# Selections issued in pairs, and the finishing of a window's rows placed behind the first expert's gates

## The diff under test

Three edits. `NEXT_AT` and `OWN_AT` now name pairs: selections (0,1), (2,3), (4,5), (6,7) stand together, before parts 86, 88, 90, 92 (before: one each before 86 to 93) and before parts 0, 2, 6, 10 (before: 0 and 1 before part 0, then one each before 2, 4, 6, 8, 10, 12). In a window that selects its own tokens and is not the first (window 3), ACT does `spread` and `normalise` after expert 0's tanh and copy, and DVE does `row_scale` and, in layer 1, the four normalising instructions (now `finish_rows`) after expert 0's gates. The adding, the statistics and the variance stay where they were, and so do windows 1 and 2.

```diff
@@ -76,8 +76,8 @@
 PAIRS = KD // 2
 SLOT_GT_AT = PARTS_CHUNK * 4
 TURN_ACT_AT = {GU_END[0] + 6: 0, **{GU_END[e] + 4: e for e in range(1, NE)}}
-NEXT_AT = {GU_END[NE - 1] + 6 + q: q for q in range(PAIRS)}
-OWN_AT = {0: (0, 1), **{2 * q - 2: (q,) for q in range(2, PAIRS)}}
+NEXT_AT = {GU_END[NE - 1] + 6 + q: (q, q + 1) for q in range(0, PAIRS, 2)}
+OWN_AT = {0: (0, 1), **{2 * q - 2: (q, q + 1) for q in range(2, PAIRS, 2)}}
 FIRST_GATES_AT = 5
 OVER_AT = 7
 PLACES_AT = 24
@@ -870,8 +870,9 @@
                         if own:
                             even_rows(w, 4)
                             even_rows(w, 6)
-                        spread(w)
-                        normalise(w, rows_ready[l])
+                        else:
+                            spread(w)
+                            normalise(w, rows_ready[l])
                     eng.wait_ge(act_turned[l], w * (NE + 1) + 1)
                     eng.activation(spread_to[0:ES, :, :], ps[0:ES, 7, 0:NE * W].rearrange("p (e s) -> p e s", e=NE),
                                    ACT.Copy).then_inc(act_ready[l], 1)
@@ -879,6 +880,9 @@
                         eng.wait_ge(parts_used, seq * PARTS_WIN + (parts0 + GU_END[e]))
                         eng.activation(th[0:ES, :], ps[0:ES, e % 2, :], ACT.Tanh, scale=0.5)
                         eng.activation(up[0:ES, :], ps[ES:2 * ES, e % 2, :], ACT.Copy).then_inc(th_ready[l], 1)
+                        if own and e == 0:
+                            spread(w)
+                            normalise(w, rows_ready[l])
                         eng.wait_ge(act_turned[l], w * (NE + 1) + (e + 2))
                         eng.activation(act[:, e % 2, :], ps[:, 6 + e % 2, 0:KF * W], ACT.Copy).then_inc(act_ready[l], 1)
                         if e == 0 and first:
@@ -1240,10 +1244,10 @@
                                     eng.wait_ge(act_ready[l], w * (NE + 1) + (r - 1))
                                 select_rows(w, r)
                         if ahead and i in NEXT_AT:
-                            r = NEXT_AT[i]
-                            if r < 2:
-                                eng.wait_ge(act_ready[l], w * (NE + 1) + (4 + r))
-                            select_rows(w + 1, r)
+                            for r in NEXT_AT[i]:
+                                if r < 2:
+                                    eng.wait_ge(act_ready[l], w * (NE + 1) + (4 + r))
+                                select_rows(w + 1, r)
                         if i % PARTS_CHUNK == 0:
                             if in_spare:
                                 eng.wait_ge(spare_in, 16 * l + 16)
@@ -1828,6 +1832,14 @@
                     if h == 1:
                         ins.then_inc(done_sem, 1)
 
+                def finish_rows(done):
+                    row_scale(done)
+                    if l == 1:
+                        for h in range(2):
+                            row_affine(h)
+                        for h in range(2):
+                            row_finish(done, h, rows_ready[l])
+
                 def window(w, first=False, own=False, ahead=False):
                     seq = w if l == 0 else w + dve_extra[0]
                     lk = SelfOrder(eng, vmoe[l])
@@ -1862,16 +1874,14 @@
                             row_stats(w, b)
                         row_var(w)
                         put_to(w)
-                        row_scale(w)
-                        if l == 1:
-                            for h in range(2):
-                                row_affine(h)
-                            for h in range(2):
-                                row_finish(w, h, rows_ready[l])
+                        if not own:
+                            finish_rows(w)
                     for e in range(NE):
                         eng.wait_ge(th_ready[l], w * NE + (e + 1))
                         lk(STT(th[0:ES, :], th[0:ES, :], 1.0, ps[0:ES, e % 2, :], ALU.add, ALU.mult))
                         TT_(th[0:ES, :], th[0:ES, :], up[0:ES, :], ALU.mult).then_inc(gated[l], 1)
+                        if own and e == 0:
+                            finish_rows(w)
                         if e == 0:
                             if first:
                                 eng.wait_ge(slots_full, 3 * l + 3)
```

## The computation

```python
def hier_moe(x, wg, bg, we, be, w_gate_up, w_down):     # 4 groups of 4 experts
    ...
    gsel = jnp.argmax(lg, axis=-1)                      # one group per token
    ...
    topv, topi = lax.top_k(le_sel, MOE_TOP_K)           # two experts of the group
    ...
    hu = jnp.einsum('td,edf->tef', xt, w_gate_up)       # 2048 -> 2 x 512 per expert
    hg, hv = jnp.split(hu, 2, axis=-1)
    act = jax.nn.silu(hg) * hv * gates[..., None].astype(x.dtype)
    out = jnp.einsum('tef,efd->td', act, w_down)        # 512 -> 2048
# around it: x = layer_norm(ALPHA * x + ffn, g, b)
```

## Baseline

| what | us |
|---|---|
| three runs | 1447.3, 1452.7, 1453.26; median 1452.7 |
| the profiled execution | 1448.16 |
| its span in the profile | 1446.1 |
| expert part of layer 0 (first selection to last down) | 389.6 to 869.7 |
| expert part of layer 1 | 950.0 to 1429.9 |

### One profiled run, no edit

How to read it: one execution, slowest core, us unless ns; L and a number is a source line. 1 busy time by engine, 2 the same in 40 slices (tenths; PEclk the granted TensorE clock), 3 DMA queues, 4 the chain that set the end, 5 groups by cost and what they waited for, 6 DMA issues and landing times.

```text
span 1446.1 us, 20719 instructions
## 1 busy us (share of the span) xinstructions
PE 1371.0 (95%) x9012; PEld 757.6 (52%) x9012; DVE 522.7 (36%) x1081; ACT 365.6 (25%) x564; POOL 28.8 (2%) x38
## 2 busy tenths in 40 slices
PE   8999999999899999999898998899999999889895
PEld 8999999999643333343233336653343233224231
DVE  6877887643332021022002118624133013102303
ACT  5667666332310120021012003321021012001101
POOL 0000001000000000000000000000000000000000
PEclk9999999999899999999999999999999999999998
DMA  9775453844599999999999988689999999999993
GB/s 305 229 226 175 152 169 104 277 155 165 203 378 392 427 388 430 427 427 428 427 426 428 426 345 318 220 281 377 426 427 428 427 427 427 426 426 428 426 428 125
DMA packets 94566, 489.03 MB, mean 338 GB/s; under 512 B 8408, under 2 KB 64664, under 8 KB 67320
## 3 DMA queue, kind: packets, MB, share of 16 engines
q1 hardware_dynamic: 89536, 468.61, 81.4%
q10 hardware_dynamic: 2266, 10.27, 2.3%
q0 software_dynamic: 2672, 8.82, 1.6%
HBM read 481.95 MB, written 16.04 MB: 344 GB/s over the span
## 4 chain that ended last, share of the span: by engine, by line
PE 76%; DMA 15%; DVE 5%; ACT 2%; issue 2%; DVEq 0%; POOL 0%; SPq 0%; ACTq 0%; POOLq 0%
PE ps L1260 22%; PE ps L1281 21%; DMA ring<-in_moe_w_down 13%; PE ps L1179 5%; PE ps L1028 5%; PE ps L1030 5%; PE ps L1029 5%; PE ps L1116 2%; PE ps L1118 2%; PE ps L1117 2%; PE ps L1203 2%; PE ps L1344 1%; DMA ring<-in_lru_w_in 1%; ACT xtok L668 1%; DVE xsel L1979 1%
## 5 line engine op out<-in xcount | busy, mean ns | idle before, releaser
L1260 PE MATMUL ps<-ring,xsel 128*64 128x512 f32 x2016 | 455.0, 600 | 16.8 <-DMA ring<-in_moe_w_gate_up 15.8
L1281 PE MATMUL ps<-ring,work 128*32 128x512 f32 x3072 | 346.2, 595 | 9.9 <-DMA ring<-in_moe_w_down 9.9
L1260 PEld LDWEIGHTS ps<-ring,xsel 128*64 128x64 f32 x2016 | 138.2, 137 | 298.9 <-issue 264.0
L1281 PEld LDWEIGHTS ps<-ring,work 128*32 128x32 f32 x3072 | 91.6, 109 | 221.4 <-issue 201.4
L1873 DVE SCALAR_TENSOR_TENSOR arena<-arena,ps 64x512 f32<-64x512 f32 x32 | 21.7, 678 | 479.5 <-ACT work L881 479.5
L1028 PE MATMUL ps<-operands,whi 128*128 128x288 f32 x512 | 152.6, 298 | 0.9 <-DVE ring_lo L1429 0.9
L1030 PE MATMUL ps<-operands,ring_lo 128*128 128x288 f32 x512 | 152.2, 297 | 0.0
L1029 PE MATMUL ps<-ring_lo,whi 128*128 128x288 f32 x512 | 151.5, 296 | 0.0
L1419 DVE TENSOR_TENSOR ring_lo<-ring,whi 128x1024 fp32r<-128x1024 f32 x96 | 115.9, 1222 | 58.9 <-ACT whi L684 58.6
L684 ACT ACTIVATE whi<-ring 128x1024 fp32r<-128x1024 f32 x96 | 100.6, 1058 | 129.0 <-PE ps L1030 71.1
L880 ACT ACTIVATE arena<-ps 64x512 f32<-64x512 f32 x32 | 18.9, 589 | 385.9 <-PE ps L1260 385.9
(11 more groups left out here) (360 smaller groups left out, 1170.7 us busy)
## 6 DMA issues: line engine op xcount, KB each, us to landing
ring<-in_moe_w_gate_up SPq DMA_DIRECT2D x126, 2048.0 KB, 18.8
ring<-in_moe_w_down SPq DMA_DIRECT2D x64, 2048.0 KB, 19.1
ring<-in_lru_w_in SPq DMA_DIRECT2D x15, 2048.0 KB, 10.2
ring<-in_lru_w_out SPq DMA_DIRECT2D x8, 2048.0 KB, 11.9
x_rows<-xtok ACTq DMA_DIRECT2D x4, 1024.0 KB, 3.9
xtok<-in_moe_w_gate_up SPq DMA_DIRECT2D x2, 2048.0 KB, 13.7
ring<-in_pool_w SPq DMA_DIRECT2D x4, 1024.0 KB, 13.5
xtok<-in_x_prompt SPq DMA_DIRECT2D x2, 1024.0 KB, 7.8
```

The costliest lines, as they stand in the source:

```text
L1260: last = mm(ps[half * ES:(half + 1) * ES, e % 2, :], xsel[:, k, e * ES:(e + 1) * ES], wt[:, half * 512:(half + 1) * 512], start=(k == 0), ...
L1281: last = mm(ps[rows:rows + QB, 2 + r, :], act[:, e % 2, f * W + slots0:f * W + slots0 + QB], wt[:, d * 512:(d + 1) * 512], start=start, st ...
```

## A guess before measuring

PE and the weight stream were taken as nearly equally long, so savings count only at stream holes or within chunk slack. -2.67 - 0.95 = -3.6 from the level 1450.4 gave 1447 us, range 1440 to 1454.

## Timing with the edit

Change in run time: -0.55%.

Measured beside the kernel before on one chip, the changed kernel took **1443.19 us** (median of 4 executions, 1441.36 to 1445.93) against 1452.98 (4 executions): a ratio of 0.9945, 95% interval 0.9926 to 0.9965. Two later comparisons gave 0.9958 (0.9944 to 0.9973) and 0.9970 (0.9959 to 0.9981). The prediction was 1447 in a range of 1440 to 1454, by a gain of 3.6 us. The time is in the range, which says little by itself: the range is 14 us wide, and the 1450.4 that the prediction took as the level of the kernel before lies in it too. What counts is the gain. The three ratios make it 4 to 8 us, about 0.5%; the medians of the first comparison are 9.8 apart, but stand on four executions each. So the two outcomes "within 0.5%" (0.78) and "faster by more" (0.16) can't be told apart here: one of three comparisons lies over the bound and two lie inside it.

The account below looks back on a forecast made before the run.

Parts of the forecast that it names:

- within 0.5%: Whole kernel: the time changes by no more than 7.3 us either way; chance 0.78.
- faster by more: Whole kernel: a gain of more than 0.5%, from the full return of waits or the runs' own spread; chance 0.16.
- What bounds the kernel: Expert parts: PE and the weight stream are nearly equally long; PE savings count only at stream holes or within chunk slack.
- Window 3, layer 0, -0.95: Of 8.1 us saved on PE there, only c20's slack of 0.95 reaches the end; the rest becomes waits for chunks.
- Window 0 and 1, layer 0, -2.67: The stream's two holes in window 0 wait for PE, so earlier free slots move the whole stream 2.67 us earlier.
- the pair, 0.24: Selections: each pair formed saves 2 x 1.24 - 2.24 = 0.24 us on PE.
- Layer 1, 0: Layer 1: 6.5 us saved on PE in window 3, but 0 reaches the end; bounds 0 and -1.8.
- the slack is about 0: Layer 1, window 3: c20 landed at about 1408.2 and PE began it at 1407.8, without waiting.
- The waits return in full: Rival, both layers: PE is the bound, all savings add to 19.0 us, level 1431; chance 0.10, in full or mostly.
- The later slot counts: Rival: window 0's holes stay and c7's issue 1.0 later costs in both layers, +1.1 us, level 1451.5; slower, 0.12.
- Does not do what it says: Rival: statistics still come last, `turn_act` goes on waiting, only pairs and window 0 remain, -2.7 us; chance 0.06.
- The signs of being wrong: Window 3 without chunk waits, landings closer than 4.9 us, or layer 1 longer by more than 1.

Follow-up runs that it names:

- half kernels: The kernel before and the changed kernel, each loading only the first half of every chunk of window 3 in both layers; ratios 1.0005 and 0.9878.
- finish_only: The kernel before with only the finishing of rows moved, selections left single; ratio 0.9988 (0.9975 to 1.0002).
- half_after: The changed kernel, loading only the first half of every chunk of window 3 in both layers; ratio 0.9878 (0.9851 to 0.9904).
- before_again: The kernel before, unchanged, run again for a second profile; ratio 1.0009 (0.9994 to 1.0024).
- all_three: The changed kernel run again, all three edits together, against the kernel before; ratio 0.9958 (0.9944 to 0.9973), or 6.1 us.

## Looking back

### Why the prediction was right, and where it was off

**What bounds the kernel: right.** PE is shown 94 to 95% busy and yet is not the bound in window 3. The pair of half kernels shows it from both sides, and finish_only by itself: 7 us off PE, 1.0 off layer 0.

**Window 3, layer 0, -0.95: right**, as mechanism and size. The wait went, `turn_act` and the ten parts came back to full clock, c20 is begun at its landing, and the predicted waits for chunks are there. They begin at c8, a little before the c13 that I named.

**Window 0 and 1, layer 0, -2.67: right in kind, too small.** The stream moved by 4.1. The mis-sized term is the pair, 0.24. Two singles and a pair among the down products of window 0, on the PE timelines of before and of after:

```profile
495.11 1.31 PE L1179 MATMUL ps<-work,xtok 96*128 96x256 f32 x4
496.34 1.92 PE L1281 MATMUL ps<-ring,work 128*32 128x512 f32 x16
498.20 1.31 PE L1179 MATMUL ps<-work,xtok 96*128 96x256 f32 x4
499.43 1.07 PE L1281 MATMUL ps<-ring,work 128*32 128x512 f32 x8
500.43 1.31 PE L1179 MATMUL ps<-work,xtok 96*128 96x256 f32 x4
```

```profile
493.98 2.24 PE L1183 MATMUL ps<-work,xtok 96*128 96x256 f32 x8
496.15 2.78 PE L1285 MATMUL ps<-ring,work 128*32 128x512 f32 x24
498.86 2.24 PE L1183 MATMUL ps<-work,xtok 96*128 96x256 f32 x8
```

The same 8 selection and 24 down products take 500.43 - 495.11 = 5.32 before and 498.86 - 493.98 = 4.88 after: **0.44** a pair. I had subtracted the selections' own lengths; from start to start the selections give 2.46 - 2.17 = 0.29, and the down products between them another 2.86 - 2.71 = 0.15, since they run in one row instead of two. I had the 0.15 nowhere, and the selections 0.05 too small. Over the whole stretch, from the end of expert 3's `turn_act` to the next window's gate-up, it is 26.58 - 24.83 = 1.75 for four pairs (forecast 0.96); in the first gate-up PE comes to `turn_act` 2.42 earlier (33.64 to 31.22 after the first selection, for before), 0.99 of it the wait and 1.43 three pairs (forecast 0.72). 2.42 + 1.75 = 4.2, and the stream's shift was 4.1. So the holes were PE's, as taken. The same term shows in half_after, where PE runs window 3 without waiting: from c20 of window 2 to c20 of window 3 it is 8.8 shorter than before in layer 0 (120.8 to 112.0), where I had 8.1 on PE, and 7.2 shorter in layer 1 (119.2 to 112.0), where I had 6.5. Both miss 0.7, what the three pairs gave beyond their 0.72.

The Trainium skill (TensorEngine Tiling (Array Packing), Key Properties under Tiling Modes) says that changing the tiling mode drains TensorE. The trace names no modes. The code gives the expert products (stationary 128x64 and 128x32) a `tile_position` and the selections (96x128) none, so I take them to be in different modes, and then a pair drops two changes. The trace agrees in so far as the same down products take 0.15 less when selections cut in once instead of twice; that a drain is the cause is not shown. The page has no figure to put beside it.

**Layer 1, 0: wrong in most executions.** The bounds were 0 and -1.8, and I took the end that my one profile showed. There the change was worth 0.3, in three others 1.3 to 1.9. The step that failed is "waited for nothing" and so "the slack is about 0", read from one execution as a property of the kernel. The slack hangs on how long the clock stays low after the stall, which varies. Mean layer 1 is 480.8 in the four profiles with the whole change there and 482.2 in the three without: about -1.5, though with three values of 479.86, 483.44 and 483.43 that is a rough mean; the four shares above have a mean of 1.3. -5.0 - 1.3 = -6.3 stands beside what the three comparisons give: 0.55%, 0.42% and 0.30% of 1450, or 8.0, 6.1 and 4.3.

**The rivals.** *The waits return in full* (1431) is out; half_after shows what window 3 would then have looked like, and needs half the stream for it. *The later slot counts* is out as well. In layer 0 c7's issue is 0.9 later (7.6 to 8.5 after the first selection), but it lands no later:

```profile
399.43 0.33 SPq L529 DMA_DIRECT2D ring<-in_moe_w_gate_up  x1
...
ring<-in_moe_w_gate_up SPq DMA_DIRECT2D x1, 2048.0 KB, 12.7
```

That is 21.2 after the first selection, and before 21.4: other loads cover it. *Does not do what it says* is out by the gates, which are 2.2 ahead of PE (I had 2.7).

**The level.** I took 1450.4 from four executions. The later medians of before, 1449.9 to 1450.5 over 19 to 30 executions, agree. That the profiled execution of before was a quick one in layer 1 was beyond what I could read from it, and that its slack there was about 0 was chance.

**The signs of being wrong** stayed away: PE waits for chunks in window 3, 24 chunks take 118.8 to 119.0, just over 4.9 each, and layer 1 did not get longer (479.86 to 479.87).

**What stays open.** Why the start, which no edit touches, varies by 5.4 us. The stretch between the expert parts, which varies by 2.6, goes with the clock: in seven profiles it was down at 0.50 to 0.58 over 2 us or more within the first 15 us behind layer 0, and the stretch takes 80.2 to 81.5; in the five others it stayed at 1.00 there, and the stretch takes 78.9 to 79.6. By stretches, first before, then before_again:

```profile
876.00:878.00 2.00, 2.00 (x6) 1.41 (x5) 0.58 (x1) 0.59 (x1) 0.00 (x0) 0.50 1.04 384
```

```profile
876.00:878.00 2.00, 2.00 (x8) 1.62 (x9) 0.71 (x2) 1.48 (x3) 0.00 (x0) 1.00 1.04 383
```

It does not go with the change: after has 1.00 there and all_three, the same kernel, 0.50 from 874 to 876. Why the clock falls in some executions and not in others stays open, there as behind the stall of layer 1, and so does why the weights of layer 1 land up to 3 us later in some. Layer 1's share is known from four profiles, not how often each size comes.

### What to carry to other kernels

Where PE and a weight stream are equally long, look for the holes of the stream and for the slack between a chunk's landing and its use: a saving ahead of a hole reaches the end whole, one behind it only up to the slack, and two savings on one slack do not add. Read what grouping saves from start to start over the whole repeating pattern, the neighbours' rows included, not from the lengths of the grouped instructions. Where PE waits for a chunk in two windows, the distance between its two starts is the length of the stream alone; what another version takes beyond it between the same two places is what PE adds. A slack of a microsecond behind a stall should be read from several executions before it is called zero.

### What was not expected of the hardware

- **The clock after one and the same stall.** After 4.1 us of waiting in layer 1, `turn_act` and the ten parts ran at a granted clock of 0.86 in one execution of the kernel before and 0.74 in another (1.00 is 2.4 GHz, 0.50 is 1.2), 11.6 and 13.2 us of work that takes 9.9 at full clock.
- **A table switch without a drain.** ACT's load of 1.28 at 771.32 ends at 772.60, and the square root starts at 772.62. The Trainium skill (ScalarE: Activation LUTs, What ACT_TABLE_LOAD costs) gives another 1380 ns for each switch to another set; no such gap is seen here, nor in the earlier trace rows.
- **The same loads, landing differently.** In layer 1 a chunk issued 35.7 after the first selection landed 13.7 us later in one execution of before and 17.7 in another, with the issues up to it alike within 0.02. Issue and time to landing, first before, then before_again:

```profile
985.68 0.33 SPq L529 DMA_DIRECT2D ring<-in_moe_w_gate_up  x1
...
ring<-in_moe_w_gate_up SPq DMA_DIRECT2D x1, 2048.0 KB, 13.7
```

```profile
986.26 0.33 SPq L529 DMA_DIRECT2D ring<-in_moe_w_gate_up  x1
...
ring<-in_moe_w_gate_up SPq DMA_DIRECT2D x1, 2048.0 KB, 17.7
```
